# Expert outputs stored eight rows to a token and added at the end, in place of an accumulating scatter

## What was changed

A scatter no longer adds. parts_dram has eight rows for each token, one for each of its experts: the row is picked by the expert's place among the eight of the token, which a scan over the mask counts (a 0 at the first expert starts the count anew for each tile). So the scatter is a plain write, needs no cleared memory and no order between scatters. In the end 18.9 MB are read back, in ten chunks of four rows to a token through six buffers (the four slots of gate and up weights, and two pairs of down slots). Of the eight rows VectorE adds three to xres; TensorE adds the other five in PSUM by matmuls with the identity, and VectorE adds that sum to xres.

```diff
 RING_W = 4
-N_SUM = 2
 def registers(nc, engine, table, at, n, low, high):
...
         gsum = sb("gsum", [P, 2, TT], F32)
-        part = m.v[:, :, :].rearrange("p t n -> p (t n)")[:, 2 * T:2 * T + TT * NE].rearrange("p (t e) -> p t e", e=NE)
-        zeros = m.w_dn[:, 2, 1, :]
+        v_rest = m.v[:, :, :].rearrange("p t n -> p (t n)")[:, 2 * T:2 * T + 3 * TT * NE].rearrange("p (a t e) -> p a t e", a=3, e=NE)
+        ranked, fresh, part = v_rest[:, 0], v_rest[:, 1], v_rest[:, 2]
         tok_i = sb("tok_r", [P, 3, TT], I32)
         tok_f = sb("tok_rf", [P, 4, TT], F32)
         cnt = m.t_two[:, :, :, :].rearrange("p j g x -> p (j g x)").rearrange("p (i e) -> p i e", e=NE)
...
                 sp.dma_start(w_dn_s[:, :, :], a["w_down_s"][0].rearrange("(k p) n -> p k n", p=P)).then_inc(ws_dn_in, 16)
-                sp.wait_ge(iota_done, 1)
-                sp.dma_start(m.sums.rearrange("(r p) n -> p r n", p=P), zeros.unsqueeze(1).to_broadcast((P, N_SUM * T // P, D))).then_inc(cleared, 16)
                 for t in range(TT):
                     sp.wait_ge(h_done, t + 1)
                     sp.dma_start(m.h_dram[t * P:t * P + rows(t), :], h_row[0:rows(t), t % 2, :]).then_inc(h_out[t % 2], 16)
...
                     load_gate_up(sp, a, m, first[s], s)
-                    if s == 2:
-                        sp.wait_ge(cleared, 16)
                     load_down(sp, a, m, first[s], s)
                 s = RING_W - 1
                 sp.wait_ge(gu_mm, 2)
...
                 pool.memset(score[:, :, :], 1.0)
-                pool.memset(zeros, 0.0)
+                pool.memset(fresh[:, :, :], 1.0)
                 pool.iota(tok_i[:, 0, :], [[-P, TT]], base=T, channel_multiplier=-1)
                 pool.iota(blk_no[:, :], [[P, TAB // P]], base=0, channel_multiplier=1, allow_small_or_imprecise_dtypes=True)
                 pool.iota(exp_row[:, :], [[1, NE]], base=0, channel_multiplier=0, allow_small_or_imprecise_dtypes=True)
+                pool.drain()
+                pool.memset(fresh[:, :, 0:1], 0.0)
                 pool.drain()
                 pool.sem_inc(iota_done, 1)
...
                 dve.drain()
-                dve.tensor_scalar(tok_f[:, 1, :], tok_f[:, 0, :], float(N_SUM), None, ALU.mult)
-                dve.tensor_scalar(tok_f[:, 3, :], tok_f[:, 2, :], float(N_SUM), None, ALU.mult)
+                dve.tensor_scalar(tok_f[:, 1, :], tok_f[:, 0, :], float(TOPK), None, ALU.mult)
+                dve.tensor_scalar(tok_f[:, 3, :], tok_f[:, 2, :], float(TOPK), 1.0, ALU.mult, ALU.add)
                 dve.drain()
                 for c in range(3):
                     dve.tensor_copy(m.pick[:, :, :, c], over_experts(tok_f[:, c, :]))
...
                 tt(gate[:, :, :], score[:, :, :], mask[:, :, :], ALU.mult)
+                dve.tensor_tensor_scan(ranked[:, :, :].rearrange("p t e -> p (t e)"), fresh[:, :, :].rearrange("p t e -> p (t e)"),
+                                       mask[:, :, :].rearrange("p t e -> p (t e)"), 0.0, ALU.mult, ALU.add)
                 dve.drain()
                 dve.tensor_reduce(gsum[:, 0, :], gate[:, :, :], AX.X, ALU.add)
                 (count, n_big, in2, r2, of2, in3, r3, of3, of4, r4, b4, end, order, first, tmp, tmp2) = (cnt[:, i, :] for i in range(16))
...
-                dve.tensor_copy(cnt_i[:, 0, :], order)
-                dve.drain()
-                ts(cnt_i[:, 1, :], cnt_i[:, 0, :], N_SUM - 1, None, ALU.bitwise_and)
-                dve.drain()
-                dve.tensor_copy(tmp2, cnt_i[:, 1, :])
-                dve.drain()
-                tt(m.pick[:, :, :, 3], over_experts(tok_f[:, 3, :]), tmp2.unsqueeze(1).to_broadcast((P, TT, NE)), ALU.subtract)
+                tt(m.pick[:, :, :, 3], over_experts(tok_f[:, 3, :]), ranked[:, :, :], ALU.subtract)
                 dve.drain()
                 dve.reciprocal(gsum[:, 1, :], gsum[:, 0, :])
                 dve.tensor_scalar(gate[:, :, :], gate[:, :, :], 2.5, None, ALU.mult)
...
         xgT = flat(m.mixT)[:, 0:2 * KD * P].rearrange("p (b k n) -> p b k n", b=2, k=KD)
-        sums = [w_gu[:, t // 2, t % 2].rearrange("p k n -> p (k n)") for t in range(TT)]
+        chunks = [w_gu[:, s].rearrange("p g k n -> p (g k n)") for s in range(RING_W)] + \
+                 [w_dn[:, 2 * h:2 * h + 2].rearrange("p s j n -> p (s j n)") for h in range(RING_W // 2)]
         sil = sb("sil", [P, DE], F32)
         act_in = sb("act_in", [P, DE], F32)
         aT = sb("aT_e", [P, 2, P], F32)
...
                     sp.wait_ge(scattered[u], all_moves)
-                for t in range(TT):
-                    sp.dma_start(sums[t][0:rows(t), :], m.sums[t * P * N_SUM:(t * P + rows(t)) * N_SUM, :].rearrange("(p a) n -> p (a n)", a=N_SUM)).then_inc(sum_in[t], 16)
+                for c in range(N_CHUNK):
+                    t, h = divmod(c, 2)
+                    b = c % len(chunks)
+                    if c >= len(chunks):
+
+                        last_t = (c - len(chunks)) // 2
+                        if h == 0:
+                            sp.wait_ge(part_used, last_t + 1)
+                        sp.wait_ge(part_mm, 2 * last_t + h + 1)
+                    sp.dma_start(chunks[b][0:rows(t), :].rearrange("p (k n) -> p k n", k=HALF_K),
+                                 m.parts[t * P * TOPK:(t * P + rows(t)) * TOPK, :].rearrange("(p k) n -> p k n", k=TOPK)[:, h * HALF_K:(h + 1) * HALF_K, :]
+                                 ).then_inc(part_in[b], 16)
                 for t in range(TT):
                     sp.wait_ge(sum_done, t + 1)
                     dst = o["y_prompt"][0, t * P:(t + 1) * P, :] if t < PT else o["y_sample"].rearrange("b s d -> (b s) d")
...
                 pool.memset(none[:, 0:1], float(T))
-                pool.memset(none[:, 1:2], float(T * N_SUM))
+                pool.memset(none[:, 1:2], float(T * TOPK))
                 pool.memset(xg, 0.0)
                 pool.memset(ys, 0.0)
-                pool.iota(sidx[:, :, :], [[0, 2], [0, 1]], base=T * N_SUM, channel_multiplier=0)
+                pool.iota(sidx[:, :, :], [[0, 2], [0, 1]], base=T * TOPK, channel_multiplier=0)
                 pool.drain()
                 pool.sem_inc(const_done, 1)
-                last_token, last_row = pool.to_reg(T - 1), pool.to_reg(T * N_SUM - 1)
+                last_token, last_row = pool.to_reg(T - 1), pool.to_reg(T * TOPK - 1)
                 def gather(b, n_idx):
                     pool.wait_ge(idx_done, n_idx)
...
                 def scatter(u):
-                    pool.indirect_dma_start(m.sums, bass.IndirectOffsetOnAxis(ap=sidx[:, u, :], axis=0),
-                                            ys[:, u, :], None, bounds_check=last_row, oob_is_err=False, compute_op=ALU.add).then_inc(scattered[u], 16)
-
-                scatter(0)
-                pool.wait_ge(scattered[0], 16)
-                scatter(1)
+                    pool.indirect_dma_start(m.parts, bass.IndirectOffsetOnAxis(ap=sidx[:, u, :], axis=0),
+                                            ys[:, u, :], None, bounds_check=last_row, oob_is_err=False).then_inc(scattered[u], 16)
+
+                for u in range(2):
+                    scatter(u)
                 for u in range(2):
                     gather(u, u + 1)
                 with pool.Fori(0, n_loops) as i:
...
                         pool.wait_ge(y_dve, i * 2 + (u + 2))
-                        pool.wait_ge(scattered[1 - u], i * 16 + 16 * (u + 1))
                         pool.sem_inc(pool_turns, 1)
                         scatter(u)
...
                     n = rows(t)
-                    dve.wait_ge(sum_in[t], 16)
-                    for k in range(N_SUM):
-                        dve.tensor_tensor(m.xres[0:n, t, :], m.xres[0:n, t, :], sums[t][0:n, k * D:(k + 1) * D], ALU.add)
+                    b, use = (2 * t) % len(chunks), (2 * t) // len(chunks) + 1
+                    acc = m.xres[0:n, t, :]
+                    dve.wait_ge(part_in[b], 16 * use)
+                    for k in range(HALF_K - 1):
+                        last = dve.tensor_tensor(acc, acc, chunks[b][0:n, k * D:(k + 1) * D], ALU.add)
                         dve.drain()
-                    dve.sem_inc(sum_done, 1)
+                    last.then_inc(part_used, 1)
+                    dve.wait_ge(part_mm, 2 * (t + 1))
+                    dve.tensor_tensor(acc, acc, (ps_y, ps_xT)[t % 2][0:n, :, :].rearrange("p a n -> p (a n)"), ALU.add).then_inc(sum_done, 1)
             @block.tensor
             def _(pe):
...
+                for t in range(TT):
+                    n = rows(t)
+                    if t >= 2:
+                        pe.wait_ge(sum_done, t - 1)
+                    for h, parts in ((0, (HALF_K - 1,)), (1, range(HALF_K))):
+                        b, use = (2 * t + h) % len(chunks), (2 * t + h) // len(chunks) + 1
+                        pe.wait_ge(part_in[b], 16 * use)
+                        for half in range(2):
+                            for k in parts:
```

(14 more changed lines are left out.)

## The computation

```python
def moe_ffn(h, p):
    score = jax.nn.sigmoid(jnp.dot(h.astype(jnp.float32), p['w_router'].astype(jnp.float32)))
    _, idx = lax.top_k(score + p['router_bias'].astype(jnp.float32), TOP_K)
    g = jnp.take_along_axis(score, idx, axis=-1)
    g = ROUTE_SCALE * g / jnp.sum(g, axis=-1, keepdims=True)
...
    def body(acc, blk):
        tb, gb, e = blk
        xb = h[tb]
        a = jax.nn.silu(xb @ w_gate_e[e]) * (xb @ w_up_e[e])
        yb = (a @ w_down_e[e]).astype(jnp.float32)
        return acc.at[tb].add(yb * gb[:, None]), None
...
    shared = (jax.nn.silu(h @ p['w_gate_s']) * (h @ p['w_up_s'])) @ p['w_down_s']
    return (acc + shared.astype(jnp.float32)).astype(h.dtype)
```

## Where the time went without the edit

| | before |
|---|---|
| median of 3 runs | 1597.64 us (1596.85 to 1601.43) |
| profiled execution | 1596.85 us, span 1595.1 us |
| TensorE busy | 1403.3 us (88%) |
| VectorE busy | 649.3 us (41%) |
| ScalarE busy | 387.8 us (24%) |
| GpSimd busy | 249.9 us (16%) |
| hardware queue q1 | 381.59 MB, 66.1% of 16 engines' span |
| software queue q0 (the gathers and scatters) | 38.83 MB, 10.1% of 16 engines' span |
| clearing of sums_dram | 4608 KB, 19.7 us to landing, issued at 686.5 us |

### Profiler output for the unedited kernel

The page is one execution under the profiler, slowest core; times in us unless marked ns, Lnnn a source line. Parts: engine busy times, 40 slices in busy tenths (PEclk is TensorE's granted clock), DMA queues, the critical chain, the costliest instruction groups (busy, mean ns, idle before and its releaser), DMA issues. The chain is left out here.

```text
span 1595.1 us, 30782 instructions
## 1 busy us (share of the span) xinstructions
PE 1403.3 (88%) x10030; PEld 746.5 (47%) x10031; DVE 649.3 (41%) x1883; ACT 387.8 (24%) x1026; POOL 249.9 (16%) x291
## 2 busy tenths in 40 slices
PE   6999799999999999788869877777998989999992
PEld 3445566666667776444533322222333333444441
DVE  1423266777576666234543222122222322233333
ACT  1112155444444444310100111111111111111110
POOL 1000200005353320000011111111111111112120
PEclk9999699999989999889889888888999999999996
DMA  8312599999879999660063999999999999976736
GB/s 305 56 27 63 179 279 295 335 302 301 302 241 300 317 310 340 219 237 27 20 274 135 373 376 380 370 374 380 368 370 366 362 371 357 356 231 191 267 84 194
DMA packets 159803, 424.09 MB, mean 266 GB/s; under 512 B 48113, under 2 KB 50194, under 8 KB 133522
## 3 DMA queue, kind: packets, MB, share of 16 engines
q1 hardware_dynamic: 142912, 381.59, 66.1%
q0 software_dynamic: 14688, 38.83, 10.1%
q10 hardware_dynamic: 2098, 2.35, 0.4%
HBM read 395.25 MB, written 42.11 MB: 274 GB/s over the span
## 5 line engine op out<-in xcount | busy, mean ns | idle before, releaser
L2431 PE MATMUL ps_gu<-ring,mixT 128*32 128x512 f32 (+2 forms) x1664 | 365.2, 635 | 71.6 <-SPq L2223 70.7
L2431 PEld LDWEIGHTS ps_gu<-ring,mixT 128*32 128x32 f32 (+2 forms) x1664 | 125.2, 141 | 307.4 <-issue 273.4
L2448 PE MATMUL ps_y<-w_dn,aT_e 128*32 128x512 f32 (+2 forms) x832 | 175.9, 598 | 4.6 <-DVE aT_e L2366 2.5
L1427 PE MATMUL ps_kT<-ident,ring 128*128 128x128 f32 x1024 | 144.3, 283 | 14.6 <-DVE ring L1093 7.7
L1427 PEld LDWEIGHTS ps_kT<-ident,ring 128*128 128x128 f32 x1024 | 116.1, 146 | 73.8 <-issue 47.5
L2364 DVE TENSOR_TENSOR act_in<-sil,ps_gu 128x256 f32<-128x256 f32 x48 | 20.2, 421 | 300.7 <-ACT sil L2304 300.7
L2257 POOL DMA_INDIRECT kT<-h_dram,idx x50 | 52.0, 1040 | 454.7 <-DVE idx L2336 454.0
L2304 ACT ACTIVATE sil<-ps_gu 128x256 f32<-128x256 f32 x48 | 18.4, 384 | 403.3 <-PE ps_gu L2431 403.3
L1093 DVE COPY ring<-ps_kT 128x512 f32<-128x512 f32 x128 | 87.9, 686 | 42.3 <-PE ps_kT L1427 41.5
L2261 POOL DMA_INDIRECT sums_dram<-qT,sidx x50 | 79.8, 1596 | 149.8 <-DVE qT L2371 138.1
L2448 PEld LDWEIGHTS ps_y<-w_dn,aT_e 128*32 128x32 f32 (+2 forms) x832 | 55.4, 132 | 92.5 <-issue 84.2
(11 more groups left out here) (506 smaller groups left out, 1809.3 us busy)
## 6 DMA issues: line engine op xcount, KB each, us to landing
ring<-in_cache_k SPq DMA_DIRECT2D x256, 256.0 KB
ring<-in_cache_v SPq DMA_DIRECT2D x256, 256.0 KB, 4.6
ring<-in_w_gate_e SPq DMA_DIRECT2D x64, 1024.0 KB
ring<-in_w_up_e SPq DMA_DIRECT2D x64, 1024.0 KB
w_dn<-in_w_down_e SPq DMA_DIRECT2D x64, 1024.0 KB
w_in<-in_w_in SPq DMA_DIRECT2D x8, 1028.0 KB, 17.1
sums_dram<-w_dn SPq DMA_DIRECT2D x1, 4608.0 KB, 19.7
ring<-in_w_out SPq DMA_DIRECT2D x1, 4096.0 KB, 13.3
```

Of the source, the lines that this page charges most:

```text
L1427: last = pe.transpose(ps_kT[:, j % 2, e * PAGE:(e + 1) * PAGE], k_places[n % RING][:, e * DA + j * P:e * DA + (j + 1) * P], m.ident[:, :])
L2431: last = pe.matmul(ps_gu[at, :].rearrange("p (g n) -> p g n", g=2), xgT[:, u, k, at], w_gu[:, place, :, k, :].rearrange("p s g n -> p (s g ...
L2448: last = pe.matmul(ps_y[at, n, :], aT[:, j, at], w_dn[:, place, j, n * 512:(n + 1) * 512].rearrange("p s n -> p (s n)"), start=(j == 0), s ...
```

## Timing with the edit

The kernel now needs 0.72% more time.

| | before | after |
|---|---|---|
| median, 13 runs each | 1595.62 us | 1606.29 us |
| lowest to highest | 1586.49 to 1601.43 us | 1596.92 to 1614.09 us |
| ratio | | 1.0072 (95% interval 1.0047 to 1.0097): slower by 0.7% |
| span of the profiled execution | 1595.1 us | 1602.2 us |
| software queue q0 | 38.83 MB, 10.1% of 16 engines' span | 38.82 MB, 6.4% |

A forecast was written before the change was run, and what follows sets the result against it. It took the expert loop as bound by its weight stream until about 1325 us, then TensorE, with a short tail behind. 1597.6 - 42 (loop) + 37 (tail) = 1592.6, said as 1592 us, range 1570 to 1618.

The forecast's parts named there:

- Step 1: Expert loop's scatters: the read-modify-write holds the DMA engines; 114 us for 18.9 MB, or 6.0 us per MB.
- Step 2: Expert loop: about 12 MB scattered while weights bound it frees 44 to 56 us, about 42 us reaching the end.
- the clearing and the order between scatters: Clearing 4.7 MB and the ordering waits between scatters: claimed to lie off the chain; no gain counted.
- Step 3: Tail after the loop: reads 18.9 MB, not 4.7, then matmuls, add and store; about 61 us against 22, +37 us.
- The rival it named: Loop and tail: only 15 us come back, half-clock TensorE adds 45 us; about 1627 us; slower given 0.38.

## Review

### Why the prediction was wrong

**What it rested on.** It forecast 1592 us, a little faster: about 42 us back in the loop, since a plain scatter frees the DMA engines for the weights, and 37 us more in the tail, which reads 18.9 MB in place of 4.7. Measured: 1606.29 against 1595.62 us, ratio 1.0072. Both terms had the right sign, and both were mis-sized, each towards the faster side: the loop's return was put too large (42 for 31), the tail too small (61 for 67.6), and the two misses together, 11 and 5 us, turned the sign of the whole. In the tail a second limit was missing besides, TensorE.

**The main cause.** The tail, from its first read to the end, grew from 22.1 to 67.6 us, 45.5 us, while the loop and its last scatter gave back 31.3 and 3.1 us. The new tail reads 18.9 MB in place of 4.7 and has TensorE and VectorE add eight rows for each token, not two, where nothing else runs beside it. With the plain scatter alone, on the old two-row layout with the old tail (its output leaves out the sum over a token's experts), the kernel took 1560.76 us, ratio 0.9769: the gain is real, about 37 us by the ratio and 35 us by the parts of its trace, and the new tail spends more than all of it.

**Step 1, the add holds DMA engine time: right.** The forecast read a price of 6.0 us per MB from the software queue's 161 us of engine time, less 47 us for the gathers. After the change the same 38.8 MB took 6.4% of 1602.2 us, 102.5 us: 58.6 us less. The queue's packet records show where: of 9472 rows of 4 KB, about half took 150 to 170 ns before and most of the others 320 to 340 ns; after, 9072 took 150 to 170 ns. The Trainium skill says in "DMA: Bandwidth & Descriptors", section "Rules for kernel authors", that an accumulating DMA reads its destination and writes it later; the trace agrees in so far as engine time went away when the add did and the bytes stayed, and a row with the add took about 328 ns, twice the 159 of a plain one.

**Step 2, how much of it the loop gets back: missed by 11 us.** The forecast took 3.65 to 4.65 us per MB as the saving, 44 to 56 us while weights bound the loop, and let 42 through. Measured over all the scattered rows, 58.6 / 18.9 = 3.1 us per MB. The term that was off is the price of a plain row: the forecast took the 2.35 us per MB of the final read, for the gathers too, and gathers and plain scatters together took 102.5 / 38.8 = 2.6. At that price, an estimate, the gathers are 52 us, not 47, an adding scatter costs 5.7 us per MB, not 6.0, and the saving is 3.1. For 12 MB that is 37 us. And TensorE stood right behind as the next limit, which fits the rest of the miss: in the kernel before the chain left the weights for TensorE at 1325 us, in the changed one at 1099 us, and from then to the loop's end TensorE was nearly always busy. The waits for weights fell from 70.7 to 51.0 us and the gate and up matmuls, at a better clock, from 365.2 to 354.0 us: 30.9 us, and the loop shortened by 31.3. That the clearing and the order between scatters were off the path was right: 0.4 us in the routing stage, and the loop is as short with that order kept (672.5 us) as without (673.4 us).

**Step 3, the tail: missed by 5 us, by the price of a matmul and by one tile.** The tail was to take 61 us and took 67.6; the last scatter landed 3.1 us sooner, not 2. The read came near its forecast, in part by luck: 51 us for reads, stores and latency were forecast; the last chunk of the fourth tile landed 44.7 us after the first issue (1534.6 to 1579.3 us), and that of the fifth, by its issue at 1564.1 us and the 23.6 us to its landing, at 53.1 us. The bytes moved at 423 to 439 GB/s up to 1575 us, but at 205 to 226 from there to 1585 us, which cost about 5 us, an estimate from 2.1 MB at either rate; the stores, put at 4 us among the reads, moved only as these ended. But behind the fourth tile's chunk the forecast put 8 matmuls at 0.6 us, 4.8 us, and the chain has matmuls of two tiles in series, 8.83 and 8.74 us. The 0.6 us was a mean duration of overlapping records: one float32 matmul of 512 columns leaves two records, which start 0.43 us apart, while each lasts 0.59 us. Twenty records, ten matmuls, take 8.75 us, so one takes 0.87 us at full clock. The trace of before held that: on its chain eight records of the down matmuls, which are four matmuls in the code, took 3.69 us.

```profile
1548.64 3.69 PE ps_y L2448 x8
```

The Trainium skill counts four passes for true float32 in "FP8 and Floating Point Precision", section "TensorE Precision Notes"; an estimate from that page, 4 x 512 columns at 2.4 GHz, is 0.85 us, and the trace agrees with 0.87. At that price five tiles take 44 us, as long as 18.9 MB at 426 GB/s. With three of the five rows that TensorE adds left out the kernel took 1598.12 us (ratio 1.0008), with half of the read left out 1596.99 us (0.9991), with both left out 1577.4 us (0.9882): in the profiled tails 6.8, 12.3 and 31.8 us less. So the tail has two limits of nearly the same length, which overlap except for the last two tiles.

**The rival it named.** It said that only 15 us would come back and that a half clock would stretch the tail, to 1627 us. Neither happened: 31 us came back, and from 1550 us to its last matmul the changed kernel's TensorE was granted the full clock, but for 0.66 in the stretch from 1580 to 1585 us, after a pause of 2.5 us.

**What stays open.** From 1575 to 1585 us the DMA engines were fully busy but moved only 205 to 226 GB/s. The packet records say that this is the last tile's reads, not the y stores. The reads have 1152 packets of 16 KB, of which the two 64-row chunks make 128; about as many, 136, took over 0.9 us, 1.29 in the median where the rest took 0.61, nearly all of them after 1576 us. The stores' packets of 4 KB start only at about 1586 us, and from 1587 to 1589 us 414 GB/s were moved. Why a chunk of 64 rows moves at half the rate was not tried.

### What to carry to other kernels

Dropping the add from a scatter may pay even where its bytes stay, but ask apart from it what the new layout costs: here the plain scatter is worth 37 us, and the eight-row layout that makes it possible costs more at the end, where nothing else runs to hide it. Price a matmul by a block of them, time over count of matmuls in the code, not by the mean duration of a record. Where freed time is to reach the end, subtract the slack of the next engine first: TensorE was already 93% busy from 1200 to 1300 us, so little more than its waits, and what its clock had lost, could come back.

### What the runs showed of the hardware that was not expected

- The same 38.8 MB of gathers and scatters took 161 us of the 16 engines' time with the add and 102.5 us without; the last scatter of the loop landed after 6.27 and 3.22 us. One 4 KB row held a DMA engine for about 328 ns with the add and 159 ns without, as long as a gathered row. GpSimd's record of one scatter was 1.59 us with the add and 1.01 us without.
- Fewer matmuls ran slower. In the tail the ten matmuls of a tile, back to back, took 8.75 us at a granted clock of 1.00 (2.4 GHz); when they were cut to four with pauses between, the granted clock averaged 0.55 to 0.79 over stretches of 10 us from 1540 to 1580 us, and the last two matmuls took 3.7 us, not 1.9 to 2.0.
- A chunk of 64 rows was read at half the rate of one of 128. Its 16 KB packets took 1.29 us in the median, against 0.61 us, with the DMA engines fully busy either way; in the kernel with three of five matmul rows left out it moved about 200 GB/s from 1570 to 1580 us, and the stores behind it 420 GB/s from 1580 to 1584 us.
